# A two-layer decoder step on one NeuronCore: centring the retention heads before the output product

### What does this kernel compute?

```python
sc = jnp.einsum('bnhd,bmhd->bhnm', qc, kc) * dmask[None]
inner = jnp.einsum('bhnm,bmhe->bnhe', sc, vc)
cross = jnp.einsum('bnhd,bhde->bnhe', qc, S) * xi[None, :, :, None]
S = S * g_c[...] + jnp.einsum('bmhd,bmhe->bhde', kc * zeta[...], vc)
...
mu = jnp.mean(o, axis=-1, keepdims=True)               # o = inner + cross, over the 64 values e of a head
var = jnp.mean(jnp.square(o - mu), axis=-1, keepdims=True)
o = ((o - mu) * lax.rsqrt(var + NORM_EPS)).reshape(B, L, RET_WIDTH)
o = o * jax.nn.silu(g)
```

### What was edited?

Before the output products, VectorE takes the head mean out of the rows of v and out of the first chunk's state rows. The two `o` products read the centred copies (`vcen`) and the centred `sbd`, so for the prompt's columns `o` comes out centred. The samples' columns are still built from uncentred values, so one product of `hmean` with their 32 columns (4 pieces x 8 samples) stays and its result is subtracted from them. It stands where four products of 264 columns stood. `oc` goes away: squares and `og` read `o`. The state product still reads the uncentred `vrow`. `vcen0` lies in the memory of `o`, `vcen1` in that of `kz`.

```diff
-         ["qS1", "qk", "o1"] + [f"mu{c}" for c in range(RC)] + ["wp0", "wp1", "wp2", "wp3"],
+         ["qS1", "qk", "o1", "mu"] + ["wp0", "wp1", "wp2", "wp3"],
...
 # TensorE, o0 and o1
+                        pe.wait_ge(vcen_ready, l + 1)
...
-  mm = pe.matmul(b[a * HD:(a + 1) * HD, c * CH:(c + 1) * CH], vrow[:, blk, c, a, :], sc[:, a, c, :],
+  mm = pe.matmul(b[a * HD:(a + 1) * HD, c * CH:(c + 1) * CH], vcen[blk][:, c, a, :], sc[:, a, c, :],
...
-                elif name[:2] == "mu":
-                    pe.wait_ge(side_free, SIDE[l, "o1"] + 1)
-                    mm = pe.matmul(b[:, 0:T], C("hmean"), o[:, int(name[2]), :], start=True, stop=True)
+                elif name == "mu":
+                    pe.wait_ge(side_free, SIDE[l, "qk"] + 1)
+                    mm = pe.matmul(b[:, 0:RC * NS], C("hmean"), qkv[:, :, :].rearrange("p c s -> p (c s)"), ...)
...
 # ScalarE
+                act.wait_ge(side_free, SIDE[l, "mu"] + 1)
                 for c in range(RC):
-                    act.wait_ge(side_free, SIDE[l, f"mu{c}"] + 1)
-                    act.activation(osq[:, c, :], oc[:, c, :], ACT.Square).then_inc(osq_ready, 1)
+                    act.activation(osq[:, c, :], o[:, c, :], ACT.Square).then_inc(osq_ready, 1)
...
 # VectorE, vt0 and vt1
-                    last = dve.tensor_copy(vrow[:, int(name[2]), :, :, :].rearrange("p c a e -> p (c a e)"), b[:, :])
+                    dve.tensor_copy(vrow[:, blk, :, :, :].rearrange("p c a e -> p (c a e)"), b[:, :])
+                    last = dve.tensor_reduce(vsum[:, blk, :], heads, mybir.AxisListType.X, ALU.add)
+                    if blk == 0:
+                        step(last)
+                        last = centre_rows(0)
...
 # VectorE, S
+                    step(dve.tensor_reduce(ssum_e[:, :], first_half, mybir.AxisListType.X, ALU.add))
                     for hp in range(2):
-                        last = dve.tensor_copy(sbd[rows, :, rows], first_half[rows, :, :])
+                        last = dve.scalar_tensor_tensor(out=sbd[rows, :, rows], in0=ssum_e[rows, :]...to_broadcast([HD, RC, HD]),
+                                                        scalar=-1.0 / HD, in1=first_half[rows, :, :], op0=ALU.mult, op1=ALU.add)
                     last.then_inc(sbd_ready, 1)
+                    centre_rows(1).then_inc(vcen_ready, 1)
...
 # VectorE, qk and mu
-                    last = dve.tensor_tensor(o[:, :, NP:T], o[:, :, NP:T], qkv[:, :, :], ALU.add)
+                    last = dve.tensor_tensor(qkv[:, :, :], qkv[:, :, :], o[:, :, NP:T], ALU.add)
...
-                    last = dve.tensor_tensor(oc[:, c, :], o[:, c, :], b[:, 0:T], ALU.subtract)
+                elif name == "mu":
+                    last = dve.tensor_tensor(o[:, :, NP:T], qkv[:, :, :], b[:, 0:RC * NS]..., ALU.subtract)
...
+            def centre_rows(blk):
+                rows = vrow[:, blk, :, :, :].rearrange("p c a e -> p (c a) e")
+                return dve.scalar_tensor_tensor(out=vcen[blk]..., in0=vsum[:, blk, :]...to_broadcast([P, HEADS, HD]),
+                                                scalar=-1.0 / HD, in1=rows, op0=ALU.mult, op1=ALU.add)
...
 # GpSimd
+                pool.wait_ge(side_free, SIDE[l, "mu"] + 1)
-                    pool.tensor_tensor(og[:, c, :], oc[:, c, :], sg[:, c, :], ALU.mult).then_inc(og_ready, 1)
+                    pool.tensor_tensor(og[:, c, :], o[:, c, :], sg[:, c, :], ALU.mult).then_inc(og_ready, 1)
```

More of the change, by code:

```diff
@@ L411, in program @@
         sbd = place("sbd", [P, RC, P])
+        o_at = at[0]
         o = place("o", [P, RC, T])
@@ L422, in program @@
         warm = place("warm", [1, 1])
+        vsum = place("vsum", [P, 2, HEADS])
+        ssum_e = place("ssum_e", [P, RC])
         wpool = place("wpool", [P, PC, P])
@@ L434, in program @@
         qxi = place("qxi", [P, RC, CH], F32, mix_at + 4096 + 4096 + 4096)
-        oc = place("oc", [P, RC, T], F32, mix_at + 4 * RC * T)
+        vcen = [place("vcen0", [P, RC, 2, HD], F32, o_at), place("vcen1", [P, RC, 2, HD], F32, mix_at)]
         osq = place("osq", [P, RC, T], F32, mix_at + 12 * RC * T)
@@ L549, in program @@
         kv_ready, sbd_ready = sem("kv_ready"), sem("sbd_ready")
+        vcen_ready = sem("vcen_ready")
         o_mh, o_ml = sem("o_mh"), sem("o_ml")
@@ L954, in side_step @@
                     mm = pe.matmul(b[:, 0:T], wpool[:, g, :], wsum[:, g, PAD:PAD + T], start=True, stop=True)
-                elif name[:2] == "mu":
-                    pe.wait_ge(side_free, SIDE[l, "o1"] + 1)
-                    mm = pe.matmul(b[:, 0:T], C("hmean"), o[:, int(name[2]), :], start=True, stop=True)
+                elif name == "mu":
+                    pe.wait_ge(side_free, SIDE[l, "qk"] + 1)
+                    mm = pe.matmul(b[:, 0:RC * NS], C("hmean"), qkv[:, :, :].rearrange("p c s -> p (c s)"), start=True, stop=True)
                 elif name == "va":
@@ L1634, in side_step @@
                 elif name[:2] == "vt":
-                    last = dve.tensor_copy(vrow[:, int(name[2]), :, :, :].rearrange("p c a e -> p (c a e)"), b[:, :])
+                    blk = int(name[2])
+                    heads = b[:, :].rearrange("p (a e) -> p a e", a=HEADS)
+                    dve.tensor_copy(vrow[:, blk, :, :, :].rearrange("p c a e -> p (c a e)"), b[:, :])
[3 more added lines that the diff above has]
+                        last = centre_rows(0)
                 elif name == "vs":
@@ L1653, in side_step @@
                     first_half = b[:, 0:half].rearrange("p (c e) -> p c e", c=RC)
+                    step(dve.tensor_reduce(ssum_e[:, :], first_half, mybir.AxisListType.X, ALU.add))
                     for hp in range(2):
                         rows = slice(hp * HD, (hp + 1) * HD)
-                        last = dve.tensor_copy(sbd[rows, :, rows], first_half[rows, :, :])
+                        last = dve.scalar_tensor_tensor(out=sbd[rows, :, rows], in0=ssum_e[rows, :].unsqueeze(2).to_broadcast([HD, RC, HD]),
+                                                        scalar=-1.0 / HD, in1=first_half[rows, :, :], op0=ALU.mult, op1=ALU.add)
                     last.then_inc(sbd_ready, 1)
+                    centre_rows(1).then_inc(vcen_ready, 1)
                     step(dve.tensor_tensor(s2[:, :, :], first_half, C("gchunk").unsqueeze(2).to_broadcast([P, RC, HD]), ALU.mult))
@@ L1682, in side_step @@
                                                     in1=mh[:, g, :].bitcast(F32), op0=ALU.mult, op1=ALU.subtract)
[L1683 to L1686, removed]
-                    last = dve.tensor_tensor(oc[:, c, :], o[:, c, :], b[:, 0:T], ALU.subtract)
+                elif name == "mu":
+                    last = dve.tensor_tensor(o[:, :, NP:T], qkv[:, :, :], b[:, 0:RC * NS].rearrange("p (c s) -> p c s", c=RC), ALU.subtract)
                 elif name == "va":
@@ L1698, in side_step @@
                 last.then_inc(side_free, 1)
+            def centre_rows(blk):
+                rows = vrow[:, blk, :, :, :].rearrange("p c a e -> p (c a) e")
+                return dve.scalar_tensor_tensor(out=vcen[blk][:, :, :, :].rearrange("p c a e -> p (c a) e"),
+                                                in0=vsum[:, blk, :].unsqueeze(2).to_broadcast([P, HEADS, HD]), scalar=-1.0 / HD,
+                                                in1=rows, op0=ALU.mult, op1=ALU.add)
             def rope(l, a):
```

1 line of the change is left out of this document (removed).

### What does the profiler show before the change?

How to read it: one execution, slowest core, us unless ns; L and a number is a source line. 1 busy time by engine, 2 the same in 40 slices (tenths; PEclk the granted TensorE clock), 3 DMA queues, 4 the chain that set the end, 5 groups by cost and what they waited for, 6 DMA issues and landing times.

```text
span 892.4 us, 14470 instructions
## 1 busy us (share of the span) xinstructions
PE 869.1 (97%) x5919; PEld 756.3 (85%) x5919; DVE 694.4 (78%) x797; ACT 541.2 (61%) x659; POOL 179.1 (20%) x190
## 2 busy tenths in 40 slices
PE   6999999999999999999999999999999999999995
PEld 6999899999999999999887777777777767777794
DVE  5796776564655588786869889898998989898976
ACT  5435654443435356355557878787778778876752
POOL 5456321100110012564411030003000100010012
PEclk9999999999999999999999999999999999999998
DMA  9993555545554554955339999999999999999801
GB/s 338 365 335 98 174 199 201 198 149 198 190 190 142 196 181 155 293 168 186 137 122 364 413 333 367 413 355 368 399 391 361 357 412 361 407 358 390 333 2 48
DMA packets 50739, 237.59 MB, mean 266 GB/s; under 512 B 4866, under 2 KB 8226, under 8 KB 42944
## 3 DMA queue, kind: packets, MB, share of 16 engines
q1 hardware_dynamic: 44672, 215.51, 64.7%
q0 software_dynamic: 5280, 20.04, 8.1%
q10 hardware_dynamic: 720, 1.10, 0.4%
HBM read 226.38 MB, written 9.63 MB: 264 GB/s over the span
## 4 chain that ended last, share of the span: by engine, by line
PE 78%; DVE 12%; ACT 4%; issue 3%; DMA 2%; POOL 1%; ACTq 0%; DVEq 0%; POOLq 0%
PE bank L727 12%; PE bank L728 11%; PE bank L729 11%; PE bank L1093 8%; PE bank L1094 8%; PE bank L1095 8%; DVE wlo L1575 5%; PE bank L1119 4%; PE bank L1118 4%; PE bank L1120 4%; ACT whi L1284 2%; DMA raw<-in_moe_w_down 1%; PE bank L854 1%; DMA o<-qk 1%; PE bank L1051 1%
## 5 line engine op out<-in xcount | busy, mean ns | idle before, releaser
L1575 DVE TENSOR_TENSOR wlo<-raw,whi 128x1408 fp32r<-128x1408 f32 (+2 forms) x292 | 466.9, 1633 | 96.1 <-ACT whi L1284 95.9
L1284 ACT ACTIVATE whi<-raw 128x1408 fp32r<-128x1408 f32 (+2 forms) x292 | 392.4, 1377 | 145.7 <-PE bank L729 82.3
L727 PE MATMUL bank<-xh,whi 128*128 128x264 f32 x672 | 194.6, 290 | 9.0 <-DVE xl L1586 8.2
L728 PE MATMUL bank<-xl,whi 128*128 128x264 f32 x672 | 192.3, 286 | 0.0
L729 PE MATMUL bank<-xh,wlo 128*128 128x264 f32 x672 | 192.1, 286 | 0.0
L1093 PE MATMUL bank<-whi,xeh 128*96 128x512 f32 (+1 forms) x384 | 143.8, 374 | 0.6 <-DVE hid L1879 0.6
L1094 PE MATMUL bank<-wlo,xeh 128*96 128x512 f32 (+1 forms) x384 | 143.6, 374 | 0.0
L1095 PE MATMUL bank<-whi,xel 128*96 128x512 f32 (+1 forms) x384 | 143.2, 373 | 0.0
L727 PEld LDWEIGHTS bank<-xh,whi 128*128 128x128 f32 x672 | 128.4, 191 | 10.4 <-DVE wlo L1966 8.2
L728 PEld LDWEIGHTS bank<-xl,whi 128*128 128x128 f32 x672 | 128.6, 191 | 0.1
L729 PEld LDWEIGHTS bank<-xh,wlo 128*128 128x128 f32 x672 | 127.9, 190 | 0.0
(11 more groups left out here) (264 smaller groups left out, 1242.8 us busy)
## 6 DMA issues: line engine op xcount, KB each, us to landing
raw<-in_moe_w_gate SPq DMA_DIRECT2D x32, 1408.0 KB, 9.2
raw<-in_moe_w_up SPq DMA_DIRECT2D x32, 1408.0 KB, 9.5
raw<-in_moe_w_down SPq DMA_DIRECT2D x40, 1024.0 KB, 8.9
raw<-in_w_in SPq DMA_DIRECT2D x17, 1024.0 KB, 6.0
raw<-in_ffn_w_down SPq DMA_DIRECT2D x16, 704.0 KB, 4.2
raw<-in_ffn_w_gate SPq DMA_DIRECT2D x10, 1024.0 KB, 4.9
raw<-in_ffn_w_up SPq DMA_DIRECT2D x10, 1024.0 KB, 5.1
raw<-in_w_o SPq DMA_DIRECT2D x8, 1024.0 KB, 11.1
```

The costliest lines, as they stand in the source:

```text
L727: pe.matmul(out, w_hi, x_hi, start=start, stop=False)
L728: pe.matmul(out, w_hi, x_lo, start=False, stop=False)
L1284: act.activation(unit_hi(u), unit_raw(u), ACT.Copy).then_inc(hi_ready, 1)
L1575: dve.tensor_tensor(unit_lo(u), unit_raw(u), unit_hi(u).bitcast(F32), ALU.subtract).then_inc(lo_ready, 1)
```

### How long did it take before?

| | before |
|---|---|
| median of 3 runs | 892.67 us |
| profiled execution, its own time | 894.15 us |
| its span, first to last instruction | 892.4 us |
| TensorE busy | 97% of the span |
| VectorE busy | 78% |
| ScalarE busy | 61% |
| GpSimd busy | 20% |
| mean granted TensorE clock | 0.993 |

### What did the forecast say?

It took TensorE, 97% busy, as the bound, with VectorE late before `win` and ScalarE's queue setting the mixer's end. 892.67 + 3.84 (part 1) + 0 + 0 gave 896.5 us, range 894.4 to 899.9.

### What happened to the run time?

The edit cost 0.78% of the run time.

The changed kernel took 899.9 us, the median of five executions (899.16 to 902.9), against 892.67 (891.75 to 894.69): the ratio is 1.0078, 95% interval 1.0062 to 1.0094, slower by 7.0 us by the ratio and by 7.2 by the medians. In a second, independent measurement the ratio was 1.0082 [1.0065, 1.0099]. The sign is as forecast, and the median stands on the upper edge of the range, 899.9. The likeliest case, 896.5 us, is not what happened. More than one term was wrong, and they must be taken apart.

What follows compares the result with a forecast made beforehand.

Steps and rivals of the forecast that it cites:

- The sign: Whole kernel: the change makes it slower, given 80%, against 15% for the same and 5% for faster.
- The likeliest case: Whole kernel: the sum of the three parts holds, 896.5 us, own range 895.6 to 897.4; chance 39%.
- part 1: VectorE after unit 6: two sums and a centring make `win` start 1.92 us later per layer, 3.84 for two.
- What bounds the kernel: Mixers: VectorE's queue between `vt0` and `sc00` delays `win`; at the end, ScalarE's silu, squares and first `mh` lead to `va`.
- rival 5: Centring at half rate: 0.52 us more per layer, and GpSimd first at the state update, 899.7 us; chance 3%.
- Part 2: State step and second chunk: VectorE 1.06 us later, covered by its idle time and a stalled 32-element product; counted 0.
- Rival 1: GpSimd's state update starts before VectorE's `wlo`, about 1.05 us per layer; both layers 898.6, one 897.5; chance 28%.
- Part 3: Head means at the mixer's end: 1.45 us less TensorE work per layer, hidden behind ScalarE's queue; counted 0, not -2.90.
- rival 2: TensorE's added idle places bring falls of the granted clock: one more gives 898.2 us, two 899.9; chance 10%.

Runs made afterwards that it cites:

- the two kernels with the centring behind `win`: Changed kernel with both sums and the first centring moved behind `win`, without and with GpSimd's wait for the split: ratios 1.0007 and 0.9992 to the kernel before.
- removal-only: Changed kernel without its sums and centrings, with the one product of head means kept: ratio 0.9988 to the kernel before, -1.1 us.
- the kernel in which GpSimd waits: Changed kernel with GpSimd's second state update made to wait for the last `wlo` of the mixer: ratio 1.0065 to the kernel before, +5.8 us.
- state-step kernel: Kernel before with only the added VectorE work at the state step, four mean products kept: ratio 1.0024, +2.1 us.
- the kernel with `wp` early: Kernel before with `wp` and `mh` moved ahead of the last chunk, and `va`, `rb` and the last `wlo` moved too: ratio 1.0049, +4.4 us.
- additions-only kernel: Kernel before with all the added VectorE sums and centrings, four mean products and `oc` kept: ratio 1.0098, +8.8 us.

### Why was the prediction right, and where not?

The sign and the mechanism of part 1 were right. That the time lies in the range is partly luck: the likeliest figure was 3.4 us too low, and the two further costs that filled the gap were each in the prediction, but as cases of 28% and 10% that exclude each other. The base is loose as well: 892.67 is the median of the first measurement, and in the three later groups the same kernel had 894.2 to 894.7. The sum carried 3.84 to a median run that "seems not to have" the fall of the clock; executions near the median of the later groups have a mean clock of 0.993 to 0.994, as the profiled one with its fall, so no run shows that.

- *What bounds the kernel*: right. VectorE between `vt0` and `sc00` is on the path, and `win` was still released by the score operation in both layers, now after 2.12 and 2.29 us (forecast: about 2.0 and 2.4).
- *Part 1*: right to the hundredth in its work. 1.92 us forecast, 1.93 found; the reduce of 512 elements from a bank took 0.68, as taken from the row of the small one. Alone it measured +5.7 us [3.9, 7.4] where 3.84 was forecast. The traces show no further wait, and the rest of 1.9 is about the clock term of those executions (1.7).
- *The half-rate rule (rival 5)*: wrong here. The page "Vector Engine (DVE) Microarchitecture Reference" of the Trainium skill, section "7. Points that are easy to get wrong", would give 1.20 us for the centring by the prediction's estimate; it took 0.69, with both inputs in SBUF and f32. (In the two kernels with the centring behind `win`, four of eight centrings took 0.88 to 1.09, beside a busy GpSimd.) The 899.7 that this rival gave is near the result by chance.
- *Part 2*: this is the step that failed. "The cover is VectorE's idle 1.05 us" held only while VectorE's `wlo` started before GpSimd's update. The lead was 1.05, the delay was forecast as 1.06, and from `sbd` to `s` the row distance grew from 0.89 to 2.07 (78.84 to 80.91), 1.18. Rival 1 is what happened, in both layers, with 4.45 for the split. "A coin's toss" was fair for 1.06 against 1.05, but the term of 0 in the sum rested on it. The measured delay is 0.46 for the reduce and 0.72 from the start of the centring to that of `s2`, where 0.60 had been counted. And the cover was too small even with the right order: with GpSimd held back the distance is 3.71 to 3.92 where no fall disturbs it, not 3.37.
- *Its price*: 1.05 us per layer was the forecast for rival 1. Between the removal-only and the changed kernel the distance to `va` is 3.37 and 4.33, 0.96: right in size. (For one layer alone the forecast's own terms give 897.6, not 897.5.) By layer 0 of the kernel in which GpSimd waits, 0.62 of it is the order and 0.34 the delay with the slowed product. (Layer 0 of the two kernels with the centring behind `win` gives 4.33 - 3.92 = 0.41 for the order.) With four mean products it was 1.46, by the state-step kernel.
- *Part 3*: counted 0; it gave 0.53 per layer. "ScalarE's queue is as long as before" was the failing sentence: the duration 1.75 for four squares was a duration with VectorE's pace in it, and without `oc` they took 1.34. That is 0.41 of the 0.53. The 1.45 us of TensorE were hidden, as said: `va` waits 1.28 where it waited 0.17.
- *The clock (rival 2)*: it happened too, 1.7 us per fall as sized from the earlier trace rows. It was set beside the other cases as if they excluded each other. But they can come together: 892.67 + 3.84 + 2 x (1.05 - 0.53) + 1.7 = 899.3, and with a second fall 901. Measured: 899.9. The 0.53 is known only after the run, and the sum is an estimate, since a fall ahead of a late VectorE costs less than 1.7 in all. That the additional wait causes the fall is not shown: seven of ten such waits had one behind them and three had none. Which executions have how many falls was seen only through their mean clock.

What stays open: how the number of falls in an execution comes about, and so up to 2.9 of the 7.3 us of the second measurement, which stand in the clock term. Filling one idle place moved the falls, and the profile of the kernel with `wp` early, with no wait in front of `va`, has four where the kernel before has one.

### What carries over to other kernels?

A duration of several instructions in a row may hold the pace of whoever feeds them; before it is called an engine's own queue, compare it with the same instruction where its inputs were ready. When two engines keep each other out, look at the order in which they start and the lead in time: a delay that uses up the lead changes which of the two waits, and its price has to be read from the new order. Putting the order right again brings back only the part that the order cost. And where TensorE is nearly always busy, an added wait can have a second price in the clock behind it. That price goes into the sum as a term with a chance, not as a rival to the other terms, and it can hide the lateness of another engine.

### What did the runs show of the hardware that was not expected?

- A reduce over groups of 64 took the same time as a copy of its input: 0.68 us for 512 elements from a bank (`vsum`, L1643) and 0.42 for 256 (`ssum_e`), and reading from SBUF it was 0.67.
- VectorE's split of 2048 elements and GpSimd's product of 1024 did not share the time: the one that started first was hardly slowed, and the other's work began when it had ended. With GpSimd first they took 2.42 and 4.45, with VectorE first 2.29 and 3.47, and 4.45 is 2.42 - 0.12 of waiting and about 2.2 of work. A lead of 0.12 us was enough. The Trainium skill says it in the page "SBUF — State Buffer", section "SBUF: two separate sides": the port pair that these two engines share goes to whichever instruction starts first, for the whole of it, and a VectorE operation with two SBUF inputs takes part in this. The trace agrees: the split has two such inputs, and so has the 32-element product that took 1.76 in place of 0.19 beside the update.
- Falls of the granted clock began while TensorE was recorded as busy, some within about 3 us behind an idle time of 1.6 to 2.3 us, others, as in the kernel before, with no such idle time ahead. All but one took 1.7 us of full-speed time, and the one in layer 1 of the additions-only kernel (396 to 404: 0.64, 0.50, 0.50, 0.65) took 3.4. With the waits filled with unread products the falls of the one profile came 6 and 16 us later.
